# The head of a two-layer encoder step: four tiles of x ahead of the modulation instead of eight, small loads moved behind, column vectors through one transpose

**Profile.** How to read it: one execution, slowest core, us unless ns; L and a number is a source line. 1 busy time by engine, 2 the same in 40 slices (tenths; PEclk the granted TensorE clock), 3 DMA queues, 4 the chain that set the end, 5 groups by cost and what they waited for, 6 DMA issues and landing times.

```text
span 1683.6 us, 28810 instructions; the slowest of 8 cores (1676.7 to 1683.6 us)
## 1 busy us (share of the span) xinstructions
PE 1563.5 (93%) x9122; PEld 773.5 (46%) x9122; DVE 876.1 (52%) x1657; ACT 695.3 (41%) x1585; POOL 282.9 (17%) x339
## 2 busy tenths in 40 slices
PE   4788999999799999999977999999979999999996
PEld 1244444555444444444433444455544444444443
DVE  1266565666544344344797656556663344434455
ACT  5163615667532222222794352366663222222243
POOL 0010001334301101000441000023441001100045
PEclk9889999999899999999997999999999999999998
DMA  7944303000706375342974022300035204223065
GB/s 244 219 79 68 61 1 51 1 1 2 108 20 88 46 110 64 58 76 27 235 235 70 2 40 40 51 1 1 2 56 81 28 1 63 27 37 51 1 210 203
DMA packets 101910, 116.19 MB, mean 69 GB/s; under 512 B 8950, under 2 KB 89414, under 8 KB 100740
## 3 DMA queue, kind: packets, MB, share of 16 engines
q0 software_dynamic: 80368, 56.99, 25.2%
q1 hardware_dynamic: 21396, 57.37, 10.4%
HBM read 151.54 MB, written 19.78 MB: 102 GB/s over the span
## 4 chain that ended last, share of the span: by engine, by line
PE 80%; DVE 5%; issue 5%; ACT 5%; DMA 4%; SPq 1%; POOL 0%; DVEq 0%; ACTq 0%; POOLq 0%
PE bank L349 72%; DMA arena<-w_in 2%; PE bank L626 2%; DMA arena<-ada_w 1%; DVE arena L1193 1%; PE bank L603 1%; PE bank L605 1%; PE bank L611 1%; ACT arena L771 1%; PE bank L640 1%; PE bank L687 1%; ACT arena L831 1%; PE bank L413 0%; PE bank L509 0%; ACT arena L986 0%
## 5 line engine op out<-in xcount | busy, mean ns | idle before, releaser
L349 PE MATMUL bank<-arena 128*128 128x512 bf16 (+2 forms) x7456 | 1389.7, 345 | 16.8 <-DVE arena L1225 4.9
L349 PEld LDWEIGHTS bank<-arena 128*128 128x128 bf16 (+1 forms) x7456 | 634.8, 99 | 724.4 <-issue 53.3
L949 ACT ACTIVATE arena<-bank 128x512 f32<-128x512 f32 (+1 forms) x240 | 125.0, 522 | 445.8 <-PE bank L349 228.3
L1336 DVE TENSOR_TENSOR arena<-bank,arena 128x512 f32<-128x512 f32 (+1 forms) x240 | 142.6, 598 | 319.9 <-PE bank L349 314.2
L1449 POOL TENSOR_SCALAR arena<-arena 128x256 bf16<-128x256 f32 x120 | 108.6, 922 | 43.9 <-DVE arena L1295 43.9
L1504 POOL TENSOR_TENSOR arena<-arena 128x1024 f32<-128x1024 f32 (+1 forms) x34 | 79.9, 2350 | 154.5 <-DVE arena L1379 134.2
L1239 DVE TENSOR_TENSOR arena<-arena,bank 128x512 bf16<-128x512 bf16 (+1 forms) x80 | 45.9, 593 | 76.5 <-ACT bank L855 76.5
L1313 DVE SCALAR_TENSOR_TENSOR arena<-bank,arena 128x256 bf16<-128x256 f32 (+1 forms) x136 | 56.4, 477 | 29.3 <-ACT arena L910 27.6
L1424 POOL DMA_DIRECT2D arena<-w_in x22 | 19.4, 887 | 304.6 <-PE bank L349 138.5
L855 ACT ACTIVATE bank<-bank 128x512 f32<-128x512 f32 (+1 forms) x80 | 39.4, 508 | 70.2 <-PE bank L349 70.2
L1374 DVE SCALAR_TENSOR_TENSOR arena<-bank,arena 128x512 f32<-128x512 f32 (+1 forms) x68 | 47.7, 743 | 32.6 <-ACT arena L975 16.7
(11 more groups left out here) (142 smaller groups left out, 1286.3 us busy)
## 6 DMA issues: line engine op xcount, KB each, us to landing
arena<-w_in POOLq DMA_DIRECT2D x22, 1024.0 KB, 14.7
arena<-xin SPq DMA_DIRECT2D x32, 512.0 KB, 12.3
arena<-w_in POOLq DMA_DIRECT2D x24, 512.0 KB, 14.6
arena<-ada_w SPq DMA_DIRECT2D x8, 1024.0 KB, 14.1
arena<-ada_w POOLq DMA_DIRECT2D x8, 1024.0 KB, 14.5
x1s<-arena SPq DMA_DIRECT2D x16, 512.0 KB, 10.9
arena<-x1s SPq DMA_DIRECT2D x16, 512.0 KB, 6.7
y<-arena SPq DMA_DIRECT2D x16, 512.0 KB, 4.7
```

Of the source, the lines that this page charges most:

```text
L349: ins = pe.matmul(out, lhsT=lhs(k), rhs=rhs(k), start=(k == 0), stop=(k == n - 1))
L949: act.activation(out=gsg[i][:, 0:Wd], in_=banks[bank("M.g", l, dm, bi, i)][:, 0:Wd], func=AF.Sigmoid).then_inc(*ev("act_M", "M.sig", l, dm ...
L1336: dve.tensor_tensor(out=t_, in0=p, in1=gsg[i][:, 0:Wd], op=ALU.mult).then_inc(*ev("dve_M", "M.mul", l, dm, bi, i))
```

**Timings so far.**

| what | value |
|---|---|
| time, median of 3 runs | 1684.42 us (1682.89 to 1685.04) |
| profiled execution | 1685.27 us; its slowest core's span 1683.6 us |
| spans of the eight cores | 1676.7 to 1683.6 us |
| granted TensorE clock, mean of a core | 0.973 to 0.976 of full |
| busy: TensorE, VectorE, ScalarE, GpSimd | 93%, 52%, 41%, 17% |
| chain that ended last | TensorE 80%, VectorE 5%, ScalarE 5%, issue 5%, DMA 4% |

**Computes.**

```python
shift, scale, gate = jnp.split((silu(c) @ ada_w + ada_b)[:, None, :], 3, axis=-1)
h = rmsnorm(x, pre_g) * (1.0 + scale) + shift
z = h @ w_in
a, g_a, u, v_b, g_b, q, k, v_c, g_c, z_lr, g_m = split_cols(z)
# A: pooled means minus token, a linear map per group, per-channel pool_scale, times silu(g_a)
y_a, new_hist = pool_mixer(a, pool_hist, pos0, pool_w, pool_scale); y_a = y_a * silu(g_a)
# B: u * (tril(W_s) @ layernorm(v_b) * sgu_g + b), times silu(g_b)
# C: gated linear attention on q, k, v_c, decay from z_lr, times silu(g_c)
m = sum_i sigmoid(gm_i) * (y_i @ w_oi);  x = x + gate * rmsnorm(m @ w_out, post_g)
```

**Patch.**

`dve_head` and `act_head` handle four tiles instead of eight; tiles 4 to 7 go into the iterations of stage A and the later groups move by one iteration or so. In SyncE's order the first four tiles of x and four chunks of `ada_w` come first, then the small constants, then the rest of `ada_w`, then eight tiles of x (4 to 11), then the small loads of the layer. `pool_scale` and `sgu_g` no longer come as columns of four-byte elements but as rows of 128 in `adr`, whose transpose is moved behind the `ada_w` products. The first projection of a block waits for each `k` slice, not for all eight. No arithmetic on x changes.

```diff
@@ tiles and orders @@
-        adcs = [rc([128, 40], F32) for _ in range(2)]
+        adcs = [rc([128, 52], F32) for _ in range(2)]
-        pscale = rc([128, 4], F32)
-        sgug_c = rc([128, 4], F32)
-        adr = [r([40, 128], F32) for _ in range(2)]
+        adr = [r([52, 128], F32) for _ in range(2)]
-        XLATE = (8, 9, 10, 11, 16, 12, 13, 14, 15)
+        XLATE = (4, 5, 6, 7, 8, 9, 10, 11, 16, 12, 13, 14, 15)
@@ from pe_setup on @@
         def pe_setup(pe):
-            pe.wait_ge(*at("k.ident"))
+            pe.wait_ge(*at("ident"))
             pe.wait_ge(*at("crow.silu"))
             b = fill(pe, "main", ("crow",), ("scT",))
             for k in range(8):
                 ins = pe.transpose(out=banks[b][:, 2 * k:2 * k + 2], in_=crow[0:2, k * 128:(k + 1) * 128],
                                    identity=ident_f[0:2, 0:2])
             ins.then_inc(*ev("pe_setup", "crow.full"))
-            pe.wait_ge(*at("adr"))
-            b = fill(pe, "main", ("adr",), ("adc",))
-            for l in range(DEPTH):
-                ins = pe.transpose(out=banks[b][:, l * 64:l * 64 + 40], in_=adr[l], identity=ident_f[0:40, 0:40])
-            ins.then_inc(*ev("pe_setup", "adr.full"))
 
         def pe_small(pe, l):
             pe.wait_ge(*at("stg", l))
@@ -418,8 +411,6 @@
 
             pe.wait_ge(*at("identb"))
             pe.wait_ge(*at("scT"))
-            for t in range(4):
-                pe_x0(pe, t)
             ab = [fill(pe, "main", ("ada", 0, cg), ("ada.row", cg)) for cg in range(4)]
             for c in range(8):
                 pe.wait_ge(*at("adaw", c))
@@ -431,7 +422,12 @@
                 if c < 7:
                     ins.then_inc(*ev("pe_ada", "ada.mm", c))
                 if c < 4:
-                    pe_x0(pe, 4 + c)
+                    pe_x0(pe, c)
+            pe.wait_ge(*at("adr"))
+            b = fill(pe, "main", ("adr",), ("adc",))
+            for l in range(DEPTH):
+                ins = pe.transpose(out=banks[b][:, l * 64:l * 64 + 52], in_=adr[l], identity=ident_f[0:52, 0:52])
+            ins.then_inc(*ev("pe_setup", "adr.full"))
             pe.wait_ge(*at("ada.row", 1))
             pe.wait_ge(*at("ada.row", 3))
             b = fill(pe, "main", ("cols",), ("modc", 0, 0))
@@ -442,7 +438,7 @@
 
         def pe_late(pe, it):
 
-            for t in {5: (8, 9, 10, 11), 8: (16, 12, 13, 14), 9: (15,)}.get(it, ()):
+            for t in {2: (4, 5, 6, 7), 6: (8, 9, 10, 11), 9: (16, 12, 13, 14), 10: (15,)}.get(it, ()):
                 pe_x0(pe, t)
 
         def pe_adac(pe, i):
@@ -484,11 +480,13 @@
                         ins.then_inc(*ev("pe_A", "A.full.h", l))
                     if it == 0:
                         pe.wait_ge(*at("w", l, "a"))
-                    if g == 0:
-                        pe.wait_ge(*at("P0.hT", l, tl[-1]))
                     b = fill(pe, "main", ("A.a", l, it), ("A.copied", l, it))
-                    mm8(pe, banks[b][:, 0:Wd], lambda k: wa[:, k, gs], lambda k: hT[:, k, c0:c0 + Wd]).then_inc(
-                        *ev("pe_A", "A.full.a", l, it))
+                    for k in range(8):
+                        if g == 0:
+                            pe.wait_ge(*at(*(("P0.hTk", 0, bi, k) if l == 0 else ("P0.hT", 1, tl[-1]))))
+                        ins = pe.matmul(banks[b][:, 0:Wd], lhsT=wa[:, k, gs], rhs=hT[:, k, c0:c0 + Wd],
+                                        start=(k == 0), stop=(k == 7))
+                    ins.then_inc(*ev("pe_A", "A.full.a", l, it))
                     if it == 0:
                         pe.wait_ge(*at("w", l, "ga"))
                     b = fill(pe, "main", ("A.g", l, it), ("A.silu", l, it))
@@ -737,7 +735,7 @@
                            func=AF.Copy).then_inc(*ev("act_P0", "P0.raw", 0, t))
 
         def act_head(act):
-            for _, s, t in steps(8, (3, 1, 0)):
+            for _, s, t in steps(4, (3, 1, 0)):
                 if s == 0:
                     act_x0_sq(act, t)
                 elif s == 1:
@@ -750,14 +748,14 @@
                                func=AF.Copy).then_inc(*ev("act_ada", "ada.row", cg))
 
         def act_late(act, it):
-            for t in {3: (8, 9), 4: (10, 11), 6: (16, 12), 7: (13, 14, 15)}.get(it, ()):
+            for t in {0: (4, 5), 1: (6, 7), 4: (8, 9), 5: (10, 11), 7: (16, 12), 8: (13, 14, 15)}.get(it, ()):
                 act_x0_sq(act, t)
-            if it == 4:
-                act_x0_rstd(act, 8, 12, 128)
-            if it == 7:
+            if it in (1, 5):
+                act_x0_rstd(act, 4 * (it // 4 + 1), 4 * (it // 4 + 2), 128)
+            if it == 8:
                 act_x0_rstd(act, 12, 16, 128)
                 act_x0_rstd(act, 16, 17, TS)
-            for t in {5: (8, 9, 10, 11), 9: (16, 12, 13, 14), 10: (15,)}.get(it, ()):
+            for t in {2: (4, 5, 6, 7), 6: (8, 9, 10, 11), 10: (16, 12, 13, 14), 11: (15,)}.get(it, ()):
                 act_x0_raw(act, t)
 
         def act_sq(act, l, t):
@@ -1006,9 +1004,11 @@
                 *ev("dve_setup", "scT"))
             dve.tensor_copy(out=scTf, in_=banks[bank("crow")][:, 0:16].rearrange("p (k s) -> p k s", s=2)).then_inc(
                 *ev("dve_setup", "scT"))
+
+        def dve_adr(dve):
             dve.wait_ge(*at("adr.full"))
             for l in range(DEPTH):
-                dve.tensor_copy(out=adcs[l], in_=banks[bank("adr")][:, l * 64:l * 64 + 40]).then_inc(*ev("dve_setup", "adc"))
+                dve.tensor_copy(out=adcs[l], in_=banks[bank("adr")][:, l * 64:l * 64 + 52]).then_inc(*ev("dve_setup", "adc"))
 
         def xslot(t):
             return XSEQ.index(t) % 4
@@ -1032,10 +1032,12 @@
                 dve.tensor_scalar(out=hT[:, k, c0:c0 + Wd], in0=hT[:, k, c0:c0 + Wd], scalar1=modcs[0][:, 8 + k, sq:sq + 1],
                                   scalar2=modcs[0][:, k, sq:sq + 1], op0=ALU.mult, op1=ALU.add).then_inc(
                     *ev("dve_P0", "P0.hT", 0, tl[-1]))
+                table[("P0.hTk", 0, bi, k)] = table[("P0.hT", 0, tl[-1])]
 
         def dve_head(dve):
-            for t in range(8):
+            for t in range(4):
                 dve_x0_xn(dve, t)
+            dve_adr(dve)
             for cg in (2, 3):
                 dve.wait_ge(*at("ada.full", 0, cg))
                 dve.tensor_copy(out=modr[:, cg * 512:(cg + 1) * 512], in_=banks[bank("ada", 0, cg)][0:2, :]).then_inc(
@@ -1052,13 +1054,12 @@
                                      op1=ALU.mult).then_inc(*ev("dve_ada", "modc", 0, 0))
             dve.wait_ge(*at("modc", 0, 0))
             dve_x0_mod(dve, 0)
-            dve_x0_mod(dve, 1)
 
         def dve_late(dve, it):
 
-            for t in {5: (8, 9, 10, 11), 8: (16, 12, 13, 14), 9: (15,)}.get(it, ()):
+            for t in {2: (4, 5, 6, 7), 6: (8, 9, 10, 11), 9: (16, 12, 13, 14), 10: (15,)}.get(it, ()):
                 dve_x0_xn(dve, t)
-            for bi in {7: (2,), 10: (4,), 11: (3,)}.get(it, ()):
+            for bi in {3: (1,), 7: (2,), 11: (4,), 12: (3,)}.get(it, ()):
                 dve_x0_mod(dve, bi)
 
         def dve_adac(dve, i):
@@ -1175,7 +1176,7 @@
                     dve.wait_ge(*at("A.full.y", l, it))
                     dve.wait_ge(*at("A.silu", l, it))
                     dve.scalar_tensor_tensor(out=ycat[:, g, c0:c0 + Wd], in0=banks[bank("A.y", l, it)][:, 0:Wd],
-                                             scalar=pscale[:, g:g + 1], in1=sga[it % 4][:, 0:Wd], op0=ALU.mult,
+                                             scalar=adcs[l][:, 40 + g:41 + g], in1=sga[it % 4][:, 0:Wd], op0=ALU.mult,
                                              op1=ALU.mult).then_inc(*ev("dve_A", "A.y", l, it))
 
         def dve_B(dve, l):
@@ -1217,7 +1218,7 @@
                 dve.scalar_tensor_tensor(
                     out=ss.rearrange("p (n i) -> p n i", i=R),
                     in0=banks[bank("B.s", l, it)][:, 0:Wd].rearrange("p (n i) -> p n i", i=R),
-                    scalar=sgug_c[:, g:g + 1],
+                    scalar=adcs[l][:, 44 + g:45 + g],
                     in1=sgub_bc[:, g * 128:g * 128 + R].unsqueeze(1).broadcast_to([128, n, R]),
                     op0=ALU.mult, op1=ALU.add).then_inc(*ev("dve_B", "B.s", l, it))
                 dve.wait_ge(*at("B.full.u", l, it))
@@ -1518,10 +1519,6 @@
                 sp.wait_ge(*at("C.full.at", 0, 16))
                 sp.wait_ge(*at("C.full.kv", 0, 16, 1))
             sp.dma_start(out=stgs[l], in_=sgu_w[l].rearrange("g i j -> i g j")).then_inc(*evd("stg", "stg", l))
-            sp.dma_start(out=pscale, in_=pool_scale[l].rearrange("(g p) -> p g", p=128),
-                         allow_slow_non_contiguous=True).then_inc(*evd("small", "small", l))
-            sp.dma_start(out=sgug_c, in_=sgu_g[l].rearrange("(g p) -> p g", p=128),
-                         allow_slow_non_contiguous=True).then_inc(*evd("small", "small", l))
             sp.dma_start(out=sgub_bc, in_=sgu_b[l].partition_broadcast(128)).then_inc(*evd("small", "small", l))
```

(28 more changed lines are left out.)

**Predicted.** The prediction took transfers, not TensorE, to bound the kernel where the change acts; -8.5 us of gain plus 7 us of price, about -2 us with the four-byte-element loads gone, made 1682.5 us, 8 times in 10 between 1676 and 1689 us.

**Effect.** Run time stayed within half a per cent, up by 0.36%.

The changed kernel takes 1690.05 us (median of 7 runs, 1689.33 us the lowest) against 1684.39 us for the kernel before, run beside it: a ratio of 1.0036 with a 95% interval of 1.0023 to 1.0049, so it is slower, by about 6 us. In some executions of any of these kernels the cores of a die show a lower granted clock and the time is longer (one of the seven here, at 1812.76 us); the medians are of all runs, the ratios leave such runs out. In the profiled execution the spans of the eight cores are 1682.0 to 1688.2 us, 1685.74 us on their mean, against 1679.65 us before; all eight now end between 2 us before and 5 us behind the slowest of before.

The account below looks back on a forecast made before the run.

Parts of the forecast that it names:

- What bounds the place: At the first projections: transfers, not TensorE, bind; TensorE stands from 67.57 to 75.39 us until `ga` lands.
- The earlier release: In the head: chunk 0, chunk 4 and the issue of `a` and `ga` come about 9 us earlier.
- The gain at the second weight: At the wait for `ga`: if both queues keep about half, it lands 8 to 9 us earlier.
- the sum: Over the whole kernel: -8.5 + 7, about -2 us with the four-byte-element loads gone, giving 1682.5 us.
- The price of the third group: In TensorE's busy stretch: tiles 4 to 7 cost waits, transposes and slower matmuls, together some 6.5 to 7 us.
- The strongest way to the other side: At `ga`: extra x is served ahead, `ga` lands only 2 us earlier, price stays, 1689 us; no separate chance given.
- The slices: At the first projection of a block: the per-slice wait gains little, as `ga`, not the modulation, is waited for last.

**Why the prediction was wrong.**

The prediction was 1682.5 us, with 1676 to 1689 us as its range and a chance of 0.25 for slower; measured were 1690.05 us. The main cause of the slowdown is the place that tiles 4 to 7 of x got in stage A, behind the weight that TensorE waits for: it costs 7.5 us there and, by a fall of the clock, 1.7 us more in stage B, and the earlier weight gives back only 3.7 us. With everything else of the change kept, and these four tiles processed in the idle time of TensorE before the second weight instead, the kernel took 1683.7 us against 1684.9 us for the kernel before (ratio 0.9990, 0.9978 to 1.0003), while the change as made has 1.0036 (1.0023 to 1.0049).

**What bounds the place: right.** The prediction said that TensorE waits for the second weight, `ga`, and not for the modulation. It still does: on core 4 the first projection stands at 56.53 us and the second weight comes at 69.70 us, after 10.19 us of idle time.

**The earlier release: right.** "About 9 us earlier" was forecast for the issue of the weights, by 2 MB less of x and fewer small issues in front. It came 9.0 us earlier, at 29.8 instead of 38.8 us on the mean of the cores, and the first product with `ada_w` 9.9 us earlier.

**The gain at the second weight: the step that failed.** The prediction went on: "if both queues keep about half, `ga` still lands 8 to 9 us earlier". It was used 3.7 us earlier (68.7 instead of 72.4 us), 4.8 us less than the -8.5 of the sum. The prediction had seen that 2 MB more of x would now travel beside the weights, had priced them at 6.6 us, and then dropped that price. It has to be paid: the 16 DMA engines were full before the change and after, so the time from the issue of the weights to the use of `ga` is the engine time of everything served in it. That was 34.2 us with 5.52 MB of SyncE's queue in it, and 39.5 us with 7.49 MB: 9.0 us earlier at the start, 5.3 us longer on the way. Nor did both queues keep about half: SyncE's part of the engine time went from 52 to 56%, as its average packet grew from 2.1 to 3.3 KB. 2 MB taken from the front of a full machine and put beside the weight are not saved, only moved; what was really won is that the engines were busy from the start: core 5 moved 17.67 MB up to the second weight in both kernels, by 75.4 us before and by 69.3 us after. With x 8 to 11 and the small loads held back until the weight had landed, the weight was used from 60.3 us, on another chip, so SyncE's queue was indeed what held it. Both had to be held: with the tiles held alone, the weight was used from 67.3 us.

The Trainium skill, "DMA: Bandwidth & Descriptors", section "Queues, rings and completion order", says that an engine takes its queues in turn, a whole packet from one before it goes to the next. The traces agree with the turns: 963 packets of one queue to 966 of the other in 60 to 70 us of the changed kernel. By that rule what a queue costs its neighbour is the time of its packets, whatever they carry, which the prediction's "about half" left out.

**The price of the third group: right for stage A.** Forecast were 6.5 to 7 us for one more group of transposes in TensorE's busy stretch, from the wait and the transposes of the group of tiles 8 to 11. From the second weight to the transposes of `sgu_w` it took 99.6 instead of 92.0 us, 7.5 us more. On the mean of the cores TensorE is busy for 82.2 instead of 79.2 us of it, the 32 transposes, and idle for 17.3 instead of 12.7 us; the wait in front of the new group alone is 3.1 to 3.8 us on seven cores. (The wait before the last group rose as well, from some 3.2 to 4.3 to 4.7 us, but it is 4.2 to 4.4 us with the tiles in the gap too, so that part isn't the new group's.) With the tiles in the gap the stretch is 92.6 us; with the tiles in stage A and the loads in the old order it is 99.4 us.

**What the sum lacked.** Between the first and the last product of the gating unit in stage B, where the change touches nothing that takes time, the kernel is 1.7 us longer (64.4 instead of 62.7 us), on each of the cores. The granted clock of TensorE falls there: behind the same wait of 1.86 us the 16 projections take 5.30 instead of 3.61 us.

```profile
206.07 3.61 PE L349 MATMUL bank<-arena 128*128 128x512 bf16 x16 [1.86 <-DVE arena L1225]
```

```profile
208.01 5.30 PE L347 MATMUL bank<-arena 128*128 128x512 bf16 x16 [1.86 <-DVE arena L1226]
```

Here are 200 to 220 us of core 5, before and then after:

```profile
200.00:220.00 20.00, 17.85 (x96) 8.39 (x94) 14.35 (x23) 6.81 (x11) 0.00 (x0) 1.00 0.58 97
```

```profile
200.00:220.00 20.00, 17.84 (x87) 8.04 (x86) 13.46 (x23) 7.49 (x13) 0.00 (x0) 0.91 0.83 106
```

The columns are the length, then busy time and instructions of TensorE, its weight loads, VectorE, ScalarE and GpSimd, then granted clock, DMA share and GB/s. TensorE is as busy (17.8 us of 20) but does 87 matmuls instead of 96, at a granted clock of 0.91 instead of 1.00; a part of the stretch is spent at the lower of its two levels, 1.2 GHz. The fall goes with the place of the four tiles: it is there on 39 of 40 cores of the five measured kernels that have them in stage A, whatever their loads, and on none of the 24 cores of the three that have not (62.7 us again with the tiles in the gap). What makes the clock fall is not shown. The sum, then: -3.7 at the second weight, +7.5 in stage A, +1.7 in stage B, +0.6 elsewhere, +6.1 us on the mean core.

**The strongest way to the other side: named, with its time.** "The extra x is served ahead of `ga`, which then lands only 2 us earlier while the price stays, 1689 us" is nearly what happened, with 3.7 for 2. It stood as an exception at the edge of the range; the DMA view of the kernel before from 60 to 70 us (both queues together at 108% of the engines), which the prediction didn't use, would have made it the likelier case.

**The slices: right that they gain little here.** Undone alone in the changed kernel the time was 1693.2 us (ratio 1.0043, 1.0027 to 1.0060), against 1.0036 with them; the intervals overlap.

**What to carry to other kernels.**

Before loads are put in another order, look whether the DMA engines are full up to the load that ends the wait; if they are, count what is served before it lands, in all queues, and only what moves behind its landing is won. Work that fills idle time in front of a wait is free where it is and costs its full length plus a new wait once it stands in the busy stretch, so a shorter head has to be weighed against the gap that is still there: here TensorE idled 10 us before the second weight while the four tiles stood behind it. And when a load is moved behind the one that matters, find the first instruction that needs it: with the small loads held back the second weight came 8.4 us earlier, and a wait of 13.45 us for them, where 3.27 us had been, took it all back.

**What the runs showed of the hardware.**

Two queues with work were served one packet each in turn, whatever the size: 871 packets of 1 KB to 866 that average 1.8 KB, 963 to 966. Removing 2 MB of 4 KB packets from one queue moved the end of the other by only 1.4 us; removing the 0.9 MB of mostly short packets behind them as well moved it by 8.4 us. In all eight kernels the engines were full over the whole transfer, and on the mean of the cores its length was the engine time served in it within 2.1 us.

The granted clock of TensorE fell for a moment around 210 us in the changed kernel, for 1.7 us of lost time, after a wait of 1.86 us for VectorE that the kernel before has as well, at the same place of its program and without the fall. The Trainium skill, "TensorE: Matmul & The Clock Gate", section "What's actually happening", says that the chip's look at the engine's activity is not aligned to the kernel's start. That alone would let the fall come and go from core to core. The traces don't show that: on the cores of the changed kernel the gating unit starts anywhere from 192.4 to 198.4 us, always with the fall, on those of the kernel before from 189.2 to 196.0 us, always without. So the moment counted from the start doesn't decide it. It goes with where the four tiles stand, and by what way is open.
